# A two-layer decoder step on eight cores: the sample tile projected first, tokens loaded already turned, and the second mixer's order changed

## The diff under test

- The host lays `w_in`, `w_out`, `w_ff1` and `w_ff2` out in the order of their SBUF tiles, so that a load reads one contiguous run for each partition, and it hands over the tokens a second time, already turned (`xtp`, `xts`).
- In layer one the turned tokens are loaded, by casting loads that GpSimd issues: the sample tile first, then super 0, later supers as their buffer comes free. There are no TensorE transposes and no ScalarE copies for them. `R` is loaded after `WOUT`, for the first residual only.
- In layer one the sample tile is projected beside super 0, block by block as the weights land (`start`), with buffers of its own (`QTS`, `KTOKS`, `VTOKS`, `MIXCS`, `GGS`, `ATS`, `XTS`). At the end of that mixer only the last norm, the feed-forward transposes of the first block and two output projections are left.
- In both layers, VectorE's gate and mask products stand ahead of statistics and shifts, and one of the two value products comes behind the first scores. In the first super of layer two both value products stand ahead of the key transposes, and ScalarE scales the last four tiles of layer one one at a time between other work.

```diff
-            for b in (WF, WQ, WG, WI, WC, WH, WB):
+            load_tokens(LAST)
+            load_win(0, WF)
+            load_tokens(0)
+            for b in (WQ, WG, WI, WC, WH, WB):
                 load_win(0, b)
+            load_tokens(1)
             load_wout(0)
...
-                pool.dma_start(out=WIN[b][:], in_=w_in[l][:, b * 512:(b + 1) * 512].rearrange("(k p) n -> p k n", p=128),
-                               max_dma_last_dim=8192).then_inc(win_ld[b], 16)
+                pool.dma_start(out=WIN[b][:], in_=w_in[l, b]).then_inc(win_ld[b], 16)
...
+            def start(l):
...
+                tokens_ready(l, LAST)
+                pe.wait_ge(win_ld[WF], 16)
+                for p in range(2):
+                    project("zf", zf_mm, WF, l, LAST, p, 128)
+                pe.wait_ge(win_ld[WQ], 16)
+                for p in range(2):
+                    project("zq", zq_mm, WQ, l, LAST, p, 128)
+                tokens_ready(l, 0)
+                for p in range(2):
+                    project("zf", zf_mm, WF, l, 0, p, NS)
+                    project("zq", zq_mm, WQ, l, 0, p, NS)
+                pe.wait_ge(win_ld[WG], 16)
+                for p in range(2):
+                    project("zg", zg_mm, WG, l, LAST, p, 128)
+                key_transposes(l, LAST)
+                scores(l, LAST, 0, NPT)
+                for p in range(2):
+                    project("zg", zg_mm, WG, l, 0, p, NS)
+                pe.wait_ge(win_ld[WI], 16)
+                values(l, LAST, 0, NPT)
+                values(l, 0, 0, 0)
+                values(l, 0, 1, 1)
+                key_transposes(l, 0)
+                scores(l, 0, 0, 0)
+                scores(l, 0, 1, 1)
+                pe.wait_ge(win_ld[WC], 16)
+                for p in range(2):
+                    project("zc", zc_mm, WC, l, LAST, p, 128)
+                project("zc", zc_mm, WC, l, 0, 0, NS)
...
+            def super_(l, s):
...
+                values(l, s, 0, i)
+                if s == 0:
                     values(l, s, 1, i1)
+                key_transposes(l, s)
+                scores(l, s, 0, i)
+                if s > 0:
+                    values(l, s, 1, i1)
+                if l > 0:
                     x_transposes(l, s + 1)
-                    scores(l, s, 1, i1)
...
+                if l == 0:
+                    mean_square(l, NPT - 1)
+                    ff_transposes(l, 0)
+                    out_projection(l, NPT - 2)
+                    out_projection(l, NPT - 1)
+                else:
+                    sample(l)
...
                     if s > 0:
                         for k in (i - 2, i - 1):
                             first_residual(l, k)
-                        for k in (i - 2, i - 1):
-                            first_statistics(l, k)
...
+                    gate_products(l, s, 0, NS)
+                    if s > 0:
+                        first_statistics(l, i - 2)
+                    gate_products(l, s, 1, NS)
+                    masked_scores(l, s, 0, i)
+                    if s > 0:
+                        first_statistics(l, i - 1)
+                        first_shift(l, i - 2)
+                        first_shift(l, i - 1)
...
+                    masked_scores(l, s, 1, i1)
```

More of the change, by code:

```diff
@@ L115, in fx, with z @@
             t.take("fx", (l, b, dk), 4, 12)
+    def z(kind, l, s, p, hold):
+        t.take(kind, (l, s, p), 16 if s < LAST else 8, hold)
+    def start(l):
+        t.take("sct", (), 2, 20)
+        for kind in ("zf", "zq"):
+            for p in range(2):
+                z(kind, l, LAST, p, 20)
+        for p in range(2):
+            z("zf", l, 0, p, 100)
+            z("zq", l, 0, p, 120)
+        for p in range(2):
+            z("zg", l, LAST, p, 40)
+        t.take("kt", (l, LAST), 2, 15)
+        t.take("sc", (l, NPT), 4, 30)
+        for p in range(2):
+            z("zg", l, 0, p, 40)
+        t.take("v", (l, NPT), 16, 20)
+        t.take("v", (l, 0), 16, 20)
+        t.take("v", (l, 1), 16, 20)
+        t.take("kt", (l, 0), 4, 15)
+        t.take("sc", (l, 0), 2, 30)
+        t.take("sc", (l, 1), 2, 30)
+        for kind, hold in (("zc", 30), ("zh", 15)):
+            for p in range(2):
+                z(kind, l, LAST, p, hold)
+            z(kind, l, 0, 0, hold)
+        t.take("p", (l, 0), 2, 15)
+        t.take("o", (l, 0), 4, 60)
+        for p in range(2):
+            z("zb", l, LAST, p, 40)
+        z("zb", l, 0, 0, 40)
+        second_half(l, 0)
@@ new lines, in second_half @@
+    def second_half(l, s):
+        t.take("p", (l, 2 * s + 1), 2, 15)
+        z("zc", l, s, 1, 30)
+        t.take("q", (l, 2 * s), 2, 15)
+        z("zh", l, s, 1, 15)
+        t.take("o", (l, 2 * s + 1), 4, 60)
+        z("zb", l, s, 1, 40)
+    def super_(l, s):
+        z("zf", l, s, 0, 40)
+        if s > 0:
+            t.take("q", (l, 2 * s - 1), 2, 15)
+        z("zq", l, s, 0, 70)
+        z("zf", l, s, 1, 40)
+        z("zq", l, s, 1, 70)
+        if s > 0:
+            wo(l, 2 * s - 2)
+            wo(l, 2 * s - 1)
+        for p in range(2):
+            z("zg", l, s, p, 40)
+        t.take("v", (l, 2 * s), 16, 20)
+        if s == 0:
+            t.take("v", (l, 1), 16, 20)
+        t.take("kt", (l, s), 4, 15)
+        t.take("sc", (l, 2 * s), 2, 30)
+        if s > 0:
+            t.take("v", (l, 2 * s + 1), 16, 20)
+        if l > 0:
+            xt(l, s + 1)
+        t.take("sc", (l, 2 * s + 1), 2, 30)
+        z("zc", l, s, 0, 30)
+        z("zh", l, s, 0, 15)
+        t.take("p", (l, 2 * s), 2, 15)
+        t.take("o", (l, 2 * s), 4, 60)
+        z("zb", l, s, 0, 40)
+        second_half(l, s)
@@ new lines, in sample @@
+    def sample(l):
+        z("zf", l, LAST, 0, 40)
+        t.take("q", (l, NPT - 1), 2, 15)
+        z("zq", l, LAST, 0, 70)
+        z("zf", l, LAST, 1, 40)
+        z("zq", l, LAST, 1, 70)
+        for p in range(2):
+            z("zg", l, LAST, p, 40)
+        t.take("v", (l, NPT), 16, 20)
+        wo(l, NPT - 2)
+        wo(l, NPT - 1)
+        fx(l, 0)
+        for p in range(2):
+            z("zc", l, LAST, p, 30)
+            z("zh", l, LAST, p, 15)
+            z("zb", l, LAST, p, 40)
+        t.take("kt", (l, LAST), 2, 15)
+        t.take("sc", (l, NPT), 4, 30)
@@ L119, in plan_banks @@
         if l == 0:
[L120 to L166, removed]
+            start(l)
+        else:
+            super_(l, 0)
+        for s in range(1, LAST):
+            super_(l, s)
+        if l == 0:
+            t.take("q", (l, NPT - 1), 2, 15)
+            fx(l, 0)
+            wo(l, NPT - 2)
+            wo(l, NPT - 1)
+        else:
+            sample(l)
         def group(g):
@@ L350, in build_program @@
     win_ld = [sm("win_ld%d" % b) for b in range(7)]
+    xts_ld = sm("xts_ld")
+    xt_ld = [sm("xt_ld%d" % k) for k in range(2)]
     x_ld = [sm("x_ld%d" % s) for s in range(NSUP)]
@@ L434, in fresh, with tokens_ready @@
                     pe.wait_ge(sem, each * t.before[1])
+            def tokens_ready(l, s):
+                if l == 0 and s == LAST:
+                    pe.wait_ge(xts_ld, 16)
+                elif l == 0:
+                    pe.wait_ge(xt_ld[s % 2], 16 * (s // 2 + 1))
+                else:
+                    pe.wait_ge(xtc_done, 2 * (tiles_of(s)[-1] + 1))
             def x_transposes(l, s):
                 for j, i in enumerate(tiles_of(s)):
[L438 to L441, removed]
+                    pe.wait_ge(ln2_done, n2(l - 1, i))
                     for half in range(2):
@@ L453, in project @@
                 fresh(t)
+                x = XTS if l == 0 and s == LAST else XTc[s % 2]
                 for k in range(2):
@@ L457, in project @@
                         ins = pe.matmul(ps[t.bank][:, k * n:(k + 1) * n], lhsT=WIN[blk][:, dk, col:col + 128],
[L458 removed]
+                                        rhs=x[:, dk, 0:n], start=dk == 0, stop=dk == 7)
                 ins.then_inc(signal, 1)
@@ new lines, in super_ @@
+            def super_(l, s):
+                i, i1 = tiles_of(s)
+                tokens_ready(l, s)
+                if s == 0:
+                    for b in (WF, WQ):
+                        pe.wait_ge(win_ld[b], 16 * (l + 1))
+                project("zf", zf_mm, WF, l, s, 0, NS)
+                if s > 0:
+                    mean_square(l, i - 1)
+                project("zq", zq_mm, WQ, l, s, 0, NS)
+                project("zf", zf_mm, WF, l, s, 1, NS)
+                project("zq", zq_mm, WQ, l, s, 1, NS)
+                if s > 0:
+                    out_projection(l, i - 2)
+                    out_projection(l, i - 1)
+                else:
+                    pe.wait_ge(win_ld[WG], 16 * (l + 1))
+                for p in range(2):
+                    project("zg", zg_mm, WG, l, s, p, NS)
+                if s == 0:
+                    pe.wait_ge(win_ld[WI], 16 * (l + 1))
+                values(l, s, 0, i)
+                if s == 0:
+                    values(l, s, 1, i1)
```

(137 more changed lines are left out.)

352 lines of the change are left out of this document (193 added, 159 removed).

## What the kernel has to compute

```python
def _layer(x, s_hgrn, conv_buf, lb, w_in, conv_w, onorm_g, w_out, ln1_g, ln1_b, w_ff1, w_ff2, ln2_g, ln2_b):
    proj = jnp.einsum('btd,dp->btp', x, w_in)          # 1024 -> 7 blocks of 512
    q, f_pre, i_val, g, gate_b, gate_c, h = jnp.split(proj, SPLITS, axis=-1)
    qh = silu(q)
    log_f = logaddexp(log(lb), log1p(-lb) + log_sigmoid(f_pre))
    kh, vh = -expm1(log_f), i_val
    o, s_new = _hgrn2(qh, log_f, kh, vh, s_hgrn)       # gated linear recurrence, 4 heads of 128
    o = rms_norm(o) * onorm_g * silu(g)
    u = gate_c * h
    full = concatenate([conv_buf, u], axis=1)
    yc = gate_b * sum(conv_w[j] * full[:, j:j + t_len] for j in range(3))
    mix = concatenate([o, yc], axis=-1) @ w_out
    x = _layer_norm(ALPHA * x + mix, ln1_g, ln1_b)
    hid = square(relu(x @ w_ff1))                      # 1024 -> 4096
    x = _layer_norm(ALPHA * x + hid @ w_ff2, ln2_g, ln2_b)
    return x, s_new, full[:, t_len:]
...
# two layers; the prompt group (2048 tokens for each core) from an empty state,
# the sample group (16 x 8 tokens for each core) from given states
```

## The kernel as it stood

| | |
|---|---|
| time, median of 3 runs | 1702.15 us (1701.28 to 1702.6) |
| the profiled execution's own time | 1701.15 us |
| its span on the slowest core (core 2) | 1699.6 us; the cores lie between 1689.5 and 1699.6 us |
| TensorE (PE) busy | 1609.9 us, 95% of the span |
| VectorE (DVE) busy | 1165.3 us, 69% |
| ScalarE (ACT) busy | 717.8 us, 42% |
| GpSimd (POOL) busy | 325.7 us, 19% |
| granted TensorE clock, mean of the slowest core | 0.991 of full speed |
| chain that ended last, by engine | PE 78%, DVE 8%, DMA 4%, issue 4%, ACT 3%, POOL 2% |

### One profiled run, no edit

One profiled execution on the slowest core, in us unless ns is written; L12 is line 12 of the kernel. 1 busy time (PEld: TensorE's weight loads), 2 busy tenths in 40 slices (PEclk: granted clock), 3 DMA queues, 4 the chain that ended last, 5 costly groups with the idle time before them and its releaser, 6 DMA issues.

```text
span 1699.6 us, 31581 instructions; the slowest of 8 cores (1689.5 to 1699.6 us)
## 1 busy us (share of the span) xinstructions
PE 1609.9 (95%) x10521; PEld 961.0 (57%) x10521; DVE 1165.3 (69%) x1941; ACT 717.8 (42%) x1384; POOL 325.7 (19%) x236
## 2 busy tenths in 40 slices
PE   4799999989999999999989999999999999999995
PEld 3577777855454444444566676777544444445442
DVE  2477777777666556667878877876776556566677
ACT  4477676653221111123376667776522111212233
POOL 3111222110270000012512221112005400000043
PEclk9999999999999999999999999999999999999998
DMA  9930000463263330342170000006524712330022
GB/s 172 167 125 2 2 2 2 64 124 110 43 90 54 50 51 5 46 68 36 23 112 2 2 2 13 1 2 91 134 83 63 109 22 32 50 50 1 13 88 111
DMA packets 83063, 94.07 MB, mean 55 GB/s; under 512 B 2592, under 2 KB 67160, under 8 KB 82908
## 3 DMA queue, kind: packets, MB, share of 16 engines
q0 software_dynamic: 41728, 52.43, 21.9%
q1 hardware_dynamic: 41180, 39.63, 7.6%
HBM read 126.51 MB, written 17.97 MB: 85 GB/s over the span
## 4 chain that ended last, share of the span: by engine, by line
PE 78%; DVE 8%; DMA 4%; issue 4%; ACT 3%; POOL 2%; DVEq 0%; another core or an unknown queue 0%; ACTq 0%; POOLq 0%; SPq 0%
PE ps L589 27%; PE ps L564 25%; PE ps L457 16%; PE ps L531 4%; DMA WIN<-w_in 3%; PE ps L465 2%; DMA S0f<-sh 2%; PE ps L540 1%; DVE R L1008 1%; POOL GG L1384 1%; DVE Bt L1063 1%; PE ps L447 1%; DVE ST L1013 1%; DVE ST L1012 1%; POOL RST L1397 1%
## 5 line engine op out<-in xcount | busy, mean ns | idle before, releaser
L564 PE MATMUL ps<-XT,F 128*128 128x512 bf16 (+1 forms) x2560 | 485.9, 347 | 2.7 <-ACT XT L880 2.7
L589 PE MATMUL ps<-F,HID 128*128 128x512 bf16 x2176 | 484.0, 380 | 3.7 <-DVE HID L1318 2.5
L970 ACT ACTIVATE SQ<-ps 128x512 f32<-128x512 f32 (+1 forms) x320 | 169.9, 533 | 685.9 <-PE ps L564 682.6
L457 PE MATMUL ps<-XTc,WIN 128*128 128x256 bf16 (+1 forms) x3456 | 380.3, 268 | 15.6 <-DMA WIN<-w_in 13.5
L1318 DVE SCALAR_TENSOR_TENSOR HID<-ps,SQ 128x512 bf16<-128x512 f32 (+2 forms) x320 | 196.7, 617 | 254.3 <-ACT SQ L970 252.5
L564 PEld LDWEIGHTS ps<-XT,F 128*128 128x128 bf16 x2560 | 228.9, 98 | 241.2 <-issue 3.4
L589 PEld LDWEIGHTS ps<-F,HID 128*128 128x128 bf16 x2176 | 211.9, 98 | 255.6 <-issue 7.9
L457 PEld LDWEIGHTS ps<-XTc,WIN 128*128 128x128 bf16 x3456 | 321.2, 98 | 59.2 <-issue 17.5
L1290 DVE TENSOR_TENSOR R<-ps,R 128x512 f32<-128x512 f32 x408 | 276.6, 688 | 63.1 <-PE ps L589 62.5
L1407 POOL TENSOR_TENSOR R<-R,LNB 128x1024 f32<-128x1024 f32 x33 | 81.3, 2486 | 189.9 <-PE ps L564 155.2
L531 PE MATMUL ps<-WOUT,MIX 128*128 128x512 bf16 x512 | 113.1, 379 | 3.1 <-DVE MIX L1121 1.9
(11 more groups left out here) (132 smaller groups left out, 1465.8 us busy)
## 6 DMA issues: line engine op xcount, KB each, us to landing
F<-w_ff POOLq DMA_DIRECT2D x32, 1024.0 KB, 19.1
WIN<-w_in POOLq DMA_DIRECT2D x14, 1024.0 KB, 17.4
R<-xp SPq DMA_DIRECT2D x16, 512.0 KB, 10.0
S0f<-sh SPq DMA_DIRECT2D x32, 256.0 KB, 2.9
hs<-S0f SPq DMA_DIRECT2D x32, 256.0 KB, 3.0
yp<-R SPq DMA_DIRECT2D x16, 512.0 KB, 2.7
WOUT<-w_out POOLq DMA_DIRECT2D x2, 2048.0 KB, 49.5
LNG<-ln_g SPq DMA_DIRECT2D x4, 512.0 KB, 11.9
```

The lines of the kernel that those rows point to most:

```text
L457: ins = pe.matmul(ps[t.bank][:, k * n:(k + 1) * n], lhsT=WIN[blk][:, dk, col:col + 128], rhs=XTc[s % 2][:, dk, 0:n], start=dk == 0, stop=d ...
L564: ins = pe.matmul(ps[t.bank][:, 0:128 * k], lhsT=F1[f][:, dk, fc * 128:(fc + 1) * 128], rhs=XT[b][:, dk, 0:128 * k], start=dk == 0, stop=d ...
L589: ins = pe.matmul(ps[t.bank][:, 0:512], lhsT=hid[:, fk, j * 128:(j + 1) * 128], rhs=F2[f][:, fk, half * 512:(half + 1) * 512], start=u == ...
L970: act.activation(out=SQ[fc % 2][:, 0:128 * k], in_=ps[t.bank][:, 0:128 * k], func=AF.Square).then_inc(sq_done, 1)
```

## Timing with the edit

Change in run time: -0.94%.

The changed kernel takes 1686.62 us (median of 4 runs), the kernel before 1702.38 us (median of 4); the ratio is 0.9906, with a 95% interval of 0.9884 to 0.9929, so it is 15.8 us faster. The profiled execution took 1685.61 us, its slowest core (core 7) spans 1684.1 us, and TensorE's busy time fell from 1609.9 to 1597.4 us. In the timings of the experiments pairs of cores sometimes ran with a granted clock of 0.81 for some 160 us, which lengthens a time by over 20 us, so the experiments are compared by the median span of the cores that were not held down ("full-clock cores", mean clock about 0.99): 1696.6 us before, 1680.2 us after. The experiments ran on two chips, on which full-clock cores of the kernel before ended at 1696.6 and 1696.0 us.

A forecast was written before the change was run, and what follows sets the result against it. The prediction took TensorE to bound the kernel, busy for 1609.9 of 1699.6 us. Its terms summed as 1702 - 16 - 10 - 7 + 4, about 1673 us, with a range of 1652 to 1690.

The forecast's parts named there:

- The turned tokens: Layer one: its 136 token transposes on TensorE disappear, half of 37.0 us or 18.5 us, of which 16 us are counted.
- The weight loads: Start of the kernel: longer runs may speed it, but the tokens join that queue, so nothing is counted.
- The sample tile beside the landing weights: Layer one: some 14 us of tile work leave the mixer's end for a start gap of about 15 us; 10 counted.
- The order in layer two: Layer two's mixer: values ahead of key transposes, mask products ahead of statistics; of 16.7 us of waits 7 go.
- The charge of 4 us for new waits in layer one: Layer one: shorter supers wait on VectorE, about 78% busy, and nothing hides the last tile's norm chain; 4 us lost.
- The path to no gain: Token loads delay weights, the sample tile adds to the start, VectorE gives back the transposes: about 1706 us; slower, chance 0.05.

## Review

### Why the direction came out as predicted and the gain about half as large

The forecast was 1673 us, 29 us faster, in a range of 1652 to 1690 us; the kernel takes 1686.6 us, 15.8 us faster. The direction and the range hold. The main cause is one that the forecast had as the smallest of its three gains: the new order in the second layer's mixer. With the old order put back in that layer alone, the median core that ran at full clock ends at 1692.1 us instead of 1680.2 us, so it brings 11.9 us of the 16. The two larger gains that were forecast, both in layer one, come to some 2 to 5 us together, after what they lost (1.8 us by the stages of core 7, 4.5 us by what is left of the 16). That the range held is in part luck: had layer two brought the 7 us of the forecast, the time would have been about 1691 us, just outside it.

- **The turned tokens, forecast 16 us.** The price of a transpose was taken from a mean over the whole span, 37.0 us for 272, or 136 ns; sixteen in a row take 1.75 us, or 109 ns. Of the 120 that the forecast counted, sixteen more lay in the start, between waits for weights, and the 104 of the later supers are thus about 11.4 us, not 16. And they were not on the path in full: with 96 of them put back in the changed kernel, some 10.5 us of work, the stage grew by only 1.5 us, and with layer one's old order they cost 4.8 us. Once TensorE has less to do in a super, the chain through VectorE (statistics, shift) and ScalarE (norm, squares) sets the pace, and TensorE waits for the squares, 7.4 us in all. With the sample tile projected last, so that each stage holds the work that it held before, the supers behind the start take 267.2 us, as they did before the change: turned tokens and new order together won nothing there.
- **The weight loads, counted as nothing.** With the sample tile last the first output projection comes at 70.1 us, against 76.1 us before the change: the last weight block is there at 55.1 us instead of 58.0 us, and a wait of 2.9 us for the output weights is gone. So the loads were worth about 6 us of the start. With the tile first these are lost in the longer start. Whether they come from the longer runs, from the turned tokens or from the later load of the residuals was not separated.
- **The sample tile beside the landing weights, forecast 10 us.** This is the step that failed. The forecast saw 15 us of TensorE waiting for weights and 14 us of work to put there, and took off 4 us because the tile's keys and scores need ScalarE and VectorE in between. But the first super needs the same two engines at that time, and the program puts the tile ahead of it on both. ScalarE stood 5.66 us before the tile's gates while the first super's first projections waited; so the 7.8 us less of waiting for loads were replaced by some 12 us of waiting for ScalarE and VectorE, and the tile's work was added to the start instead of filling it. The first output projection came 17.6 us later than with the tile last, the stage behind it became 13.4 us shorter, and the whole costs 5.5 us: with the tile projected last and the rest of the change kept, full-clock cores end at 1674.7 us instead of 1680.2 us, and the kernel takes 1679.4 us.
- **The order in layer two, forecast 7 us.** The mechanism was right and the size too small: of 16.7 us of waits for residuals, masks and keys only 0.8 us are left, and waits for the squares of 4.2 us came instead (0.4 us before); the mixer stage fell from 333.9 to 322.2 us.
- **The charge of 4 us for new waits in layer one.** It was for waits like those of layer two, as VectorE is close to full, and for the chain of the last tile's norm. Waits did appear, but for the squares and not on the scores, and the size was 9.6 us of TensorE idle in that stage, of which the end of the mixer is only some 1.3 us. About half of it comes from the change's own order: layer one had no such waits before, and there the new order makes the chain longer. With the old order back in layer one's later supers alone, full-clock cores end at 1675.0 us, 5.2 us earlier, and the stage takes 249.4 us instead of 253.8 us.
- **The path to no gain** named the tile adding its work to the start and VectorE giving the transposes back, and both of these happened in large part; of layer one it was the nearer account. Its first part, that token loads delay the weights, did not happen: with the tile last and the tokens still loaded turned, the start was 6 us shorter than before the change. What it left out is layer two's order, which made the gain.

### What to carry to other kernels

An idle gap on the busiest engine can take more work only if the engines that the work passes through are free there too and take their instructions in an order that lets the older work go first; look at what the in-order queues of the other engines hold at that moment before counting the gap as a gain. When work is taken off the engine that bounds a pipeline, ask how long the next chain is, and price it by putting the work back in one stage. An order that removes waits in one stage is not free in a stage that had none. A stage that became shorter may only have handed its work to another: compare it with that work put back.

### What the runs showed of the hardware

On one chip, in the four kernels with one part of the change put back, pairs of neighbouring cores (0 and 1, 2 and 3, and so on) ran in some executions for some 160 us with a granted TensorE clock of 0.81 of full speed, between its two levels of 1.2 and 2.4 GHz, mostly while other cores of the same execution stayed at 1.00. Three of the traces show the level; elsewhere, as in every such execution with the sample tile last, it is inferred from a mean clock of 0.97 and a span some 20 us longer. In the execution traced with layer one's old order put back, cores 0 to 5 had it and cores 6 and 7 had not; on core 0 it lasted from about 81 to 242 us. Ahead of it TensorE on core 0 had stood still for about 4 us near 72 us, run at half speed, and then worked without a gap; but core 7 had done the same and went back to full speed, so this alone does not tell which core is held down. The windows of the two cores show it:

```profile
core 0: us, PE busy (x) PEld busy (x) DVE busy (x) ACT busy (x) POOL busy (x), PEclk, DMA share, GB/s
100.00:225.00 125.00, 125.00 (x865) 88.59 (x863) 89.62 (x154) 71.41 (x132) 21.67 (x21) 0.81 0.12 32
```
```profile
100.00:225.00 125.00, 122.84 (x1027) 93.69 (x1026) 100.54 (x183) 81.93 (x154) 27.63 (x24) 1.00 0.11 24
```

In the same 125 us core 0 does 865 matmuls and core 7 does 1027, and the cores of this kernel that it fell on end 23.9 us later (median 1698.9 against 1675.0 us). The Trainium skill, in "TensorE: Matmul & The Clock Gate", Part 1, describes a limit of 13/16 of the clock that takes a whole die once three of its cores run dense matmuls. The level agrees with these rows, 0.81; that it takes a whole die while the load lasts does not, since here cores 4 and 5 had it and cores 6 and 7 of their die had not, and all eight were at 1.00 from 250 to 300 us with TensorE busy for 48.8 to 50.0 of those 50 us.

With longer runs in the weight loads, and the turned tokens added to them, the casting loads took a little less time for their bytes: that queue moved 52.43 MB in 41728 packets and 21.9% of the engines' time before, and 56.89 MB in 8208 packets and 21.2% after, which is 12% less time for each megabyte with a fifth of the packets. With the sample tile last the same packets and bytes took 19.8%, so the figure depends on what runs beside them too.
